# A decoder layer on eight cores: the input projections in four pieces among the tiles of the step before

**Trace summary.** How to read it: one execution, slowest core, us unless ns; L and a number is a source line. 1 busy time by engine, 2 the same in 40 slices (tenths; PEclk the granted TensorE clock), 3 DMA queues, 4 the chain that set the end, 5 groups by cost and what they waited for, 6 DMA issues and landing times.

```text
span 1188.2 us, 11503 instructions; the slowest of 8 cores (1167.4 to 1188.2 us)
## 1 busy us (share of the span) xinstructions
PE 990.2 (83%) x4712; PEld 465.4 (39%) x4712; DVE 519.3 (44%) x903; ACT 213.2 (18%) x289; POOL 128.9 (11%) x148
## 2 busy tenths in 40 slices
PE   4999999999999999898769999834888778666665
PEld 3555455555446556433124543621333332111111
DVE  4524576568866644402011000469999871000001
ACT  4523223233334544200011100110000000000000
POOL 1000000000000000000000010042343323322310
PEclk9889999889999988888999998867565557999999
DMA  9988888999999889999999999989999999999996
GB/s 271 332 288 284 263 283 299 328 314 312 329 343 340 259 295 282 292 342 341 335 343 340 339 341 331 295 269 338 339 328 341 338 330 340 341 330 343 337 335 239
DMA packets 54692, 376.26 MB, mean 317 GB/s; under 512 B 6104, under 2 KB 6232, under 8 KB 10480
## 3 DMA queue, kind: packets, MB, share of 16 engines
q1 hardware_dynamic: 34048, 235.80, 59.8%
q0 software_dynamic: 18432, 134.23, 33.3%
q10 hardware_dynamic: 2160, 5.51, 1.5%
HBM read 373.94 MB, written 0.52 MB: 315 GB/s over the span
## 4 chain that ended last, share of the span: by engine, by line
PE 49%; DMA 35%; DVE 7%; issue 7%; ACT 1%; SPq 1%; POOL 0%; DVEq 0%; POOLq 0%; ACTq 0%
DMA ring<-d_peer_v,expert_rows 16%; PE psum L422 14%; DMA ring<-d_peer_u,expert_rows 6%; PE psum L435 5%; PE psum L465 5%; PE psum L466 5%; PE psum L467 5%; DMA ring<-d_k 3%; DMA ring<-d_q 3%; PE psum L439 3%; DMA ring<-d_mix 3%; PE psum L651 3%; DMA ring<-d_xo 2%; DVE work L1419 2%; DMA ring<-d_cg 2%
## 5 line engine op out<-in xcount | busy, mean ns | idle before, releaser
L772 PE MATMUL psum<-ring,act_spread 128*64 128x512 f32 x512 | 125.8, 617 | 63.6 <-DMA ring<-d_peer_v,expert_rows 63.6
L755 PE MATMUL psum<-x_rows,pick_row 128*128 128x512 f32 x256 | 139.0, 668 | 29.3 <-DVE work L1419 29.1
L1419 DVE SCALAR_TENSOR_TENSOR work<-ring,psum 128x1024 f32<-128x1024 f32 x128 | 148.2, 1218 | 16.7 <-DMA ring<-d_peer_u,expert_rows 15.3
L465 PE MATMUL psum<-x_hi,w_hi 128*128 128x512 f32 x256 | 107.0, 418 | 14.8 <-DVE w_lo L1016 11.2
L422 PE MATMUL psum<-ring,work 128*64 128x512 f32 x384 | 98.8, 663 | 17.5 <-DMA ring<-d_q 8.4
L1258 DVE SCALAR_TENSOR_TENSOR residual<-residual,psum 128x1024 f32<-128x1024 f32 x3 | 3.7, 1222 | 239.9 <-PE psum L772 194.7
L466 PE MATMUL psum<-x_lo,w_hi 128*128 128x512 f32 x256 | 104.7, 409 | 0.0
L467 PE MATMUL psum<-x_hi,w_lo 128*128 128x512 f32 x256 | 104.5, 408 | 0.0
L755 PEld LDWEIGHTS psum<-x_rows,pick_row 128*128 128x128 f32 x256 | 60.4, 293 | 106.7 <-DVE work L1419 106.3
L422 PE MATMUL psum<-ring,x_window 128*64 128x512 f32 x384 | 95.5, 650 | 2.3 <-DMA ring<-d_gconf 1.3
L772 PEld LDWEIGHTS psum<-ring,act_spread 128*64 128x64 f32 x512 | 32.5, 139 | 157.6 <-DMA ring<-d_peer_v,expert_rows 108.7
(11 more groups left out here) (226 smaller groups left out, 1038.6 us busy)
## 6 DMA issues: line engine op xcount, KB each, us to landing
ring<-d_cg SPq DMA_DIRECT2D x16, 1024.0 KB, 17.4
ring<-d_ca SPq DMA_DIRECT2D x16, 1024.0 KB, 13.0
ring<-d_gr SPq DMA_DIRECT2D x16, 1024.0 KB, 9.8
ring<-d_grnn SPq DMA_DIRECT2D x16, 1024.0 KB, 12.9
ring<-d_gconf SPq DMA_DIRECT2D x16, 1024.0 KB, 15.1
ring<-d_rnn SPq DMA_DIRECT2D x16, 1024.0 KB, 14.3
ring<-d_cfo SPq DMA_DIRECT2D x16, 1024.0 KB, 9.3
ring<-d_mix SPq DMA_DIRECT2D x16, 1024.0 KB, 29.5
```

The costliest lines, as they stand in the source:

```text
L465: pe.matmul(xr_bank, wh, xh, start=kk == 0, stop=False)
L755: ins = pe.matmul(psum[:, 2 + 2 * (i % 3) + b, :], pick[:, t * QUAD:(t + PARTS) * QUAD], x_rows[:, k * HALF + b * BANK:k * HALF + (b + 1) ...
L772: ins = pe.matmul(psum[k * OWN:(k + 1) * OWN, b, :], spread[:, n * OWN:(n + 1) * OWN], ring[g % SLOTS_ALL][:, k * HALF + b * BANK:k * HALF ...
L1419: dve.scalar_tensor_tensor(junk[k][:, :], ring[t % SLOTS_ALL][:, k * HALF:(k + 1) * HALF], 1.0, pair(1 + i % 3), ALU.mult, ALU.mult, accum ...
```

**Old kernel.**

| what | value |
|---|---|
| median of 3 runs | 1188.22 us (1188.04 to 1188.69) |
| the profiled execution | 1190.06 us; span of its slowest core, core 6: 1188.2 us |
| spans of the 8 cores | 1167.4 to 1188.2 us |
| granted TensorE clock, median of die 0, die 1 | 0.881, 0.857 |
| TensorE, VectorE, ScalarE busy | 990.2, 519.3, 213.2 us |
| TensorE busy from 60 to 480 us | 417.7 of 420 us |
| DMA share, 60:90, 90:120, 120:150, 150:180 us | 0.81, 0.86, 0.85, 0.88 |
| DMA share, 300:330, 330:360, 360:390 us | 1.00, 1.00, 0.99 |
| DMA share, 390:420, 420:450, 450:480, 480:510 us | 0.82, 0.90, 0.90, 0.90 |
| DMA share, 510:540, 540:570, 570:600, 600:650, 650:700 us | 1.00, 1.00, 0.99, 1.00, 1.00 |
| granted clock 470:475, 475:480, 480:485, 485:490 us | 0.81, 0.81, 0.99, 1.00 |

**Computes.**

```python
proj = x @ w_in + b_in
xr, gr, ca, cg, g_rnn, g_conf = jnp.split(proj, IN_SPLITS, axis=-1)
xr = _causal_dwconv(xr, rnn_conv_w, rnn_conv_b)          # 4 taps
h = _rg_lru(xr, rnn_w_a, rnn_b_a, rnn_w_x, rnn_b_x, rnn_lambda)
y_rnn = (h * jax.nn.gelu(gr)) @ w_rnn_out
c = ca * jax.nn.sigmoid(cg)
c = _causal_dwconv(c, conf_dw_w, conf_dw_b)              # 31 taps
c = jax.nn.silu(_layer_norm(c, conf_ln_g, conf_ln_b))
y_conf = c @ w_conf_out + b_conf_out
merged = jax.nn.sigmoid(g_rnn) * y_rnn + jax.nn.sigmoid(g_conf) * y_conf
return merged @ w_mix_out

# _rg_lru, for each of 16 blocks of 128 features
r = sigmoid(xb @ w_a + b_a); i = sigmoid(xb @ w_x + b_x)
a = exp(-8 * r * softplus(-lam)); u = sqrt(1 - a**2) * (i * xr)
h[t] = a[t] * h[t-1] + u[t]
```

**Change tried.** The projection of chunk c + 1 is multiplied in step c, in four pieces of 12 matmuls at the places that `SPOTS` gives, and only chunk 0 has its own ahead of everything. The gates of a step go ahead of its third or fourth tile. The weights of the projections are loaded up to a step earlier, and split in two places of the step. `conf_stat(1)` goes one tile later. A constant's load moves behind the first tiles.

```diff
--- before.py
+++ after.py
@@ -117,6 +117,18 @@
 SLOTS, REST = mixer_order()
+XR_LOAD_AT = [len(tiles) - 1 for tiles in SLOTS]
+
+
+def piece_spots(c):
+
+    n = len(SLOTS[c])
+    first = 3 if c in (3, 6) else 1
+    spots = [first + ((n - first) * j + 2) // 4 for j in range(4)]
+    return spots, 3 if n > 5 else 2
+
+
+SPOTS = [piece_spots(c) for c in range(KC)]
 HEAD_ORDER = (0, 2, 1, 3)
 HEAD_CHUNKS = [hd * HC + k for hd in HEAD_ORDER for k in range(HC)]
@@ -129,12 +141,12 @@
 def load_order():
-    order = [("xw", 0), ("xr", 0), ("xw", 1), ("xw", 2), ("xw", 3)]
+    order = [("xw", 0), ("xr", 0), ("xw", 1), ("xw", 2), ("xw", 3), ("xr", 1)]
     for c, tiles in enumerate(SLOTS):
         for i, t in enumerate(tiles):
             order.append(t)
-            if i == 1 and c + 1 < KC:
-                order.append(("xr", c + 1))
+            if i == XR_LOAD_AT[c] and c + 2 < KC:
+                order.append(("xr", c + 2))
     return order + REST, LATER
@@ -347,7 +359,7 @@
                         sp.dma_start(vec[:, :], dram["vecs"]).then_inc(vec_in, 16)
                         sp.dma_start(mask[:, :], dram["mask"]).then_inc(mask_in, 16)
                         sp.dma_start(gw[:, :], dram["gates_w"][0]).then_inc(gw_in, 16)
-                    if t == ("xr", 1):
+                    if t == SLOTS[0][-1]:
                         sp.dma_start(consts[:, :], dram["consts"]).then_inc(const_in, 16)
                     if t == ("rnn", KC - 1):
@@ -451,13 +463,14 @@
                                            src[:, j * P:(j + 1) * P], square[IDENT])
                     ins.then_inc(E.sem, E.mark(f"T_{name}"))
-                def xr(c, s):
-
-                    if c:
+                def xr(c, j):
+
+                    s = j // 2
+                    if c and j == 0:
                         pe.wait_ge(V.sem, V.at(f"xp{c - 1}"))
                     pe.wait_ge(w_lo_made, 2 * c + s + 1)
-                    for k in range(HK):
-                        kk = s * HK + k
+                    for kk in range(4 * j, 4 * j + 4):
+                        k = kk - s * HK
                         if c == 0 and k % 2 == 0:
                             pe.wait_ge(x_lo_made, kk // 2 + 1)
                         wh, wl = w_hi[s][:, k * P:(k + 1) * P], w_lo[s][:, k * P:(k + 1) * P]
@@ -465,7 +478,8 @@
                         pe.matmul(xr_bank, wh, xh, start=kk == 0, stop=False)
                         pe.matmul(xr_bank, wh, xl, start=False, stop=False)
                         ins = pe.matmul(xr_bank, wl, xh, start=False, stop=kk == KC - 1)
-                    ins.then_inc(xr_half, 1)
+                    if j % 2:
+                        ins.then_inc(xr_half, 1)
                 def lru_gates(c):
                     pe.wait_ge(V.sem, V.at(f"gw_lo{c}"))
@@ -501,14 +515,17 @@
                     square_tile(2, hown[:, at(k)], ("rnn", k), k == 0, k == KC - 1)
+                for j in range(4):
+                    xr(0, j)
+                pe.wait_ge(x96_made, 4)
                 for c in range(KC):
-                    xr(c, 0)
-                    xr(c, 1)
-                    if c == 0:
-                        pe.wait_ge(x96_made, 4)
-                    if c == 11:
-                        conf_stat(1)
+                    spots, gates_at = SPOTS[c]
                     for i, t in enumerate(SLOTS[c]):
+                        if c == 11 and i == 1:
+                            conf_stat(1)
+                        for j in range(4):
+                            if c + 1 < KC and spots[j] == i:
+                                xr(c + 1, j)
                         if c == 3 and i == 2:
                             pe.wait_ge(const_in, 16)
                             window_transposes(0)
@@ -518,7 +535,7 @@
                             pe.wait_ge(A.sem, A.at("gr_tm"))
                             pe.wait_ge(V.sem, V.at("gr_tm"))
                             transposes("gr", xres, 3)
-                        if i == len(SLOTS[c]) - 1:
+                        if i == gates_at:
                             lru_gates(c)
                             if c == 10:
                                 conf_stat(0)
@@ -540,6 +557,11 @@
                             if n == "gconf":
                                 pe.wait_ge(V.sem, V.at("gr_bias"))
                             square_tile(3, xown(k), t, k == 0, k == KC - 1)
+                    if gates_at == len(SLOTS[c]):
+                        lru_gates(c)
+                    for j in range(4):
+                        if c + 1 < KC and spots[j] == len(SLOTS[c]):
+                            xr(c + 1, j)
                 for t in REST:
                     lru_out(t[1])
                 pe.wait_ge(V.sem, V.at("merged"))
@@ -878,6 +900,10 @@
                         act.activation(sp[0], sp[1], ACT.Exp, scale=-1.0).then_inc(A.sem, A.mark("sp_exp"))
                         act.wait_ge(V.sem, V.at("sp_w"))
                         act.activation(sp[3], sp[2], ACT.Ln).then_inc(A.sem, A.mark("sp_ln"))
+                    if c == 0:
+                        w_his(1, 0)
+                    if c + 1 < KC:
+                        w_his(c + 1, 1)
                     if c in (3, 6):
                         window_in(c // 6)
                     if c == 3:
@@ -885,9 +911,6 @@
                         act.wait_ge(V.sem, V.at("ca0"))
                         load_row(act, "b_cg1", xres)
                         load_row(act, "b_ca1", gfm)
-                    if c + 1 < KC:
-                        w_his(c + 1, 0)
-                        w_his(c + 1, 1)
                     if c == 7:
                         act.wait_ge(V.sem, V.at("gr_arg"))
                         act.activation(xres[:, :], xres[:, :], ACT.Tanh, scale=GELU_C).then_inc(A.sem, A.mark("gr_tanh"))
@@ -907,6 +930,8 @@
                         act.activation(r1[1][:, :], r1[0][:, :], ACT.Tanh, scale=0.5)\
                            .then_inc(A.sem, A.mark("conf_tanh"))
                     lru_second(c)
+                    if c + 2 < KC:
+                        w_his(c + 2, 0)
                     if c + 1 < KC and (c + 1) % GATE_PAIR == 0:
                         load_gates(c + 1)
                     if c == 10:
@@ -1179,8 +1204,9 @@
                     lru_conv(c)
                     if c == 0:
                         softplus()
+                    if c == 0:
+                        w_los(1, 0)
                     if c + 1 < KC:
-                        w_los(c + 1, 0)
                         w_los(c + 1, 1)
                     if c == 11:
                         dve.wait_ge(A.sem, A.at("conf_sd"))
@@ -1205,6 +1231,8 @@
                         dve.wait_ge(A.sem, A.at("gr_tanh"))
                         own(dve.scalar_tensor_tensor(gfm[:, :], xres[:, :], 1.0, gfm[:, :], ALU.add, ALU.mult), "gelu")
                     lru_second(c, mine[-3:])
+                    if c + 2 < KC:
+                        w_los(c + 2, 0)
                     if c == 7:
                         done, gelu = (v[:, :].rearrange("p (j h t) -> p j h t", h=2, t=OWN)[:, :, 0, :]
                                       for v in (hown, gfm))
```

**Outcome.** The kernel now needs 1.3% more time.

Median 1203.26 us against 1188.01 us; the ratio to the kernel before is 1.0131 (95% interval 1.0093 to 1.0168). On a second chip the same two kernels gave 1176.56 and 1163.63 us, ratio 1.0124 (1.0091 to 1.0157). The forecast was 1197 us, slower. The ratios leave out executions in which one die runs slower at a lower clock; the traced execution of the changed kernel is one of them (die 1 is 1.3% behind die 0). It took 8.7 us more than the traced one of the kernel before, where the medians lie 15.2 us apart, so what follows compares single cores with their clock.

What follows compares the result with a forecast made beforehand. TensorE was taken to bound the kernel up to about 485 us, the DMA after that. Costs of +7, +3, +2.5 and +1 to 2 us, less 1 to 2 us and some absorption, gave about +9 us: 1197 us, range 1184 to 1207.

Steps and rivals of the forecast that it cites:

- four costs on TensorE and the ring: Group edges +7 us, second projection's weights +3 us, last ring tile +2.5 us, window's gates +1 to 2 us.
- absorbed where the DMA is full: Some of the added cost was expected to vanish where the DMA is already full, leaving about +9 us.
- TensorE bounds the mixer, and the later loads hang on its end: Up to about 485 us TensorE bounds; DMA share under one in steps 1 to 14; later loads await the last projection.
- the shorter wait for the last chunk of the scan: In the DMA-limited stretch, this wait goes too, but buys nothing.
- A group costs about 0.2 us, +7 us: Between tiles and projection groups, each further group costs about 0.2 us; 58 groups instead of 16, +7 us.
- 1 MB ahead of the first tile, +3 us: At the start, the second projection's weights come ahead of the first tile: 1 MB at about 330 GB/s, +3 us.
- The last tile of the ring, +2.5 us: Tile rnn 15 can be asked for only when cfo 11 is used, after the last projection: +2.5 us DMA time.
- Waits on tiles that go, -1 to -2 us: TensorE's waits on tiles: a smoother demand takes away 1 to 2 us.
- The window's gates, +1 to 2 us: The gates of the window have one projection fewer to hide behind: +1 to 2 us.
- The clock as the way to the other side: Short groups may keep the last projection's clock up, saving up to 1.7 us a step: 1178 us; faster 0.24.

**Why the prediction was right, and which sizes were off.**

The forecast was 1197 us (1184 to 1207), slower, by four costs on TensorE and the ring. Measured: 1203.26 us, ratio 1.0131 on one chip and 1.0124 on another. The direction and the paths were right; the size, +9 us against +15 us, was too small. The costs named add up to 12 to 13 us, and about 3 us were then taken off as absorbed where the DMA is full, from no row.

**The main cause.** The projections are interrupted by tiles, and TensorE pays for each interruption, in the part of the kernel that it bounds. From the first tile to the end of the last projection there are 58 changes from tiles into projections or gates instead of 30, at 0.30 us each: 8.4 us.

The 0.30 us are read from starts within one trace (0.33 us behind a group's first matmul and 0.32 us behind its last, 0.23 us inside) and from the medians of the stretch. It is found again in whole kernels, once the time that TensorE sits idle is taken out of the stretch. At full clock, with the one tile added that lies outside the stretch in two of them, that leaves 411.3 us with 30 changes (all groups joined again, new order of loads kept), 418.3 us with 52 (first group later), 420.0 us with 58 (the change) and 431.2 us with 88 (eight groups): 0.31 to 0.37 us per change. In the kernel before with nothing but 18 more changes it rose from 405.3 to about 411.4 us at equal clock, 0.34 us each.

On top come waits for VectorE, the later first tile and the end of the ring. Joining the groups again did not make the kernel faster, as TensorE then waited 10.9 us and over 16 us for tiles on the two cores without a 0.81 clock in the mixer. On the slowest core of the two traces the load that opens the second part of the kernel went from 482.3 to 490.5 us, and what lies behind took 706.0 and 706.4 us. The account of these traces, core 6, in which the fourth row is what is left, so that the sum must come out:

| term | us |
|---|---|
| first tile, 31.4 to 34.2 us | +2.8 |
| 28 more changes at 0.30 us | +8.4 |
| one tile fewer ahead of the end of the last projection | -1.9 |
| waits for VectorE and what is left (403.5 to 414.5 us of full clock is +11.0) | +4.5 |
| clock, 0.895 to 0.913 | -7.8 |
| last `rnn` tile ahead of `mem` | +2.2 |
| sum | +8.2 |

Of the 4.5 us left, 1.3 us are idle time (2.3 us before, 3.6 us after), some 1.5 us are an estimate of what the conversion to full clock adds (418.1 us at a clock of 0.993 against 411.3 us at 0.913 without idle time, times the step from 0.895 to 0.913), and the rest stays open.

On the chip where the mean clock was the same for both kernels (0.905 and 0.906) nothing is given back, and the median span of a core grew by 15.3 us. Of these 11.8 us are accounted for: 2.8 us for the first tile as on the first chip, 6.8 us for the changes less the tile (418.1 us without idle time, against 411.3 us in the variant with the groups joined again, which at a lower equal clock matched the kernel before, 405.1 to 407.1 against 405.3 us), and 2.2 us at the end of the ring. The other 3.5 us fit the waits for VectorE, 4.2 to 5.8 us a core in the changed kernel's trace there, but the kernel before was not traced on that chip. That the traced pair on the first chip differs by 8.2 us, near the forecast +9, is luck: the clock hides there what the forecast left out.

**TensorE bounds the mixer, and the later loads hang on its end.** Right: from the load of `mem` on, the rest was 700.7 to 706.4 us on all 16 cores of the two traces, and the shorter wait for the last chunk of the scan (2.1 to 0.2 us) bought nothing. One reading was wrong: the DMA share does not stay under one in these steps. It is 1.00 from 300 to 360 us in the kernel before, and the waits for tiles in the changed kernel lie at 349 to 360 us (1.9 us on core 0, 2.2 us on core 2).

**A group costs about 0.2 us, +7 us.** Right in mechanism, and near in total (8.4 us) by two errors that cancel, which is luck. A group costs 0.30 us: the delay ahead of its first matmul was left out. The 42 more groups are only 28 more changes, as many stand beside the gates. With eight groups instead of four, all cores at full clock, the load of `mem` came 5.7 us later for 30 more changes, about 0.2 us each. TensorE itself took 11.2 us more, and waits that grew shorter took some 4 us back.

**1 MB ahead of the first tile, +3 us.** Right: 2.8 us on core 6, wait 3.0 to 6.2 us. With the weights loaded behind the first two tiles, in the variant with one block, the first tile came 3 us earlier.

**The last tile of the ring, +2.5 us.** Right: 2.2 us more, on every core.

**Waits on tiles that go, -1 to -2 us.** Right on core 6, where 1.3 us went. On cores 0, 2 and 5, 1.2 to 2.2 us of waits for `rnn` tiles came in.

**The window's gates, +1 to 2 us.** Wrong: no such wait is in the trace. In its place the prediction missed the padded input. In the changed kernel the next projection starts one tile into a step (three in two of the steps) and needs VectorE to have emptied the accumulator of the one before. VectorE's instruction for it, steps 8 to 11, start, duration and, in brackets where there is any, its idle time before; first in the kernel before, then in the changed one:

```profile
299.29 0.75 DVE L1044 SCALAR_TENSOR_TENSOR lru_padded<-psum,vec,mask 128x512 f32<-128x512 f32 x1 [0.23 <-PE psum L467]
330.43 0.75 DVE L1044 SCALAR_TENSOR_TENSOR lru_padded<-psum,vec,mask 128x512 f32<-128x512 f32 x1 [3.02 <-PE psum L467]
363.50 0.75 DVE L1044 SCALAR_TENSOR_TENSOR lru_padded<-psum,vec,mask 128x512 f32<-128x512 f32 x1 [1.46 <-PE psum L467]
387.05 0.75 DVE L1044 SCALAR_TENSOR_TENSOR lru_padded<-psum,vec,mask 128x512 f32<-128x512 f32 x1 [1.10 <-PE psum L467]
```

```profile
309.42 0.75 DVE L1069 SCALAR_TENSOR_TENSOR lru_padded<-psum,vec,mask 128x512 f32<-128x512 f32 x1
337.63 0.74 DVE L1069 SCALAR_TENSOR_TENSOR lru_padded<-psum,vec,mask 128x512 f32<-128x512 f32 x1
374.61 0.74 DVE L1069 SCALAR_TENSOR_TENSOR lru_padded<-psum,vec,mask 128x512 f32<-128x512 f32 x1
397.79 0.74 DVE L1069 SCALAR_TENSOR_TENSOR lru_padded<-psum,vec,mask 128x512 f32<-128x512 f32 x1
```

Before, VectorE stood ready and waited for TensorE in all 16 steps. After, it comes without a pause from other work in seven of them, these four included, and TensorE waits in steps 8, 10 and 12: 2.5 us on the slowest core, 5.6 and 5.7 us on two cores with a higher clock. With the first group one or two tiles later these waits were gone, and on its two cores with full clock `mem` went out 7 us earlier, of which six changes fewer explain 1.8 us.

**The clock as the way to the other side.** The rival was real and was given too simple a form. In the one pair of traces from the first chip the clock of the first 500 us is higher after the change on all eight cores, from 0.94 to 0.98 on core 0, which ended no later. That the interleaving raised it is not shown. On another chip the kernel before ran 160 to 320 us of its mixer at a granted clock of 0.81, depending on the core, and took 1201.8 us, while the changed kernel ran without and took 1173.6 us in its one run. On a third, with equal clocks, the change was 1.24% slower. What brings the long cuts about stays open: a cut of 160 us also fell on variants with four groups. And whether they would make the change faster in the median on the chips that show them was not tried with more than that one run.

The Trainium skill, page TensorE: Matmul & The Clock Gate, under "Seeing it yourself", tells of a peak-current limiter that sets the clock to 13/16 on dense matmuls. The 0.81 of these windows agrees. The page says that the limiter takes the whole die; here the measurement differs, since with the first group later cores 2 and 3 kept a clock of 1.00 while cores 0 and 1 of their die had 160 us at 0.81.

**What to carry to other kernels.**

Where TensorE is the limit, cutting a run of matmuls into groups among others of another kind has a price that a busy share of 100% hides: read it from the starts at the edges of a group (0.30 us here) and multiply. Moving work a step ahead also moves its deadline for the engine that empties the accumulator; look at whether that engine waits before its instruction or comes to it late. When runs differ by the clock, divide the bounded stretch into full-clock time (length times granted clock) and the rest, take the idle time of the engine out of it, and compare cores of equal clock. Here that gave 0.31 to 0.37 us per change from kernels whose medians said nothing.

**What was not expected of the hardware.**

The granted clock has a level of 0.81 in the mixer, between the two levels of 1.2 and 2.4 GHz. On the first chip it came in pieces of up to 21 us, about one a step, 142 us in sum on core 0 and 245 us on core 6 with the kernel before; on two others mostly in pieces of 160 us. It comes and goes for pairs of cores (0 and 1, 2 and 3, 4 and 5, 6 and 7), and goes with medians of the kernel before from 1163.6 to 1201.9 us from chip to chip, two and a half times what the change itself costs.
